# First layer of a two-layer hybrid decoder: token tiles loaded in turn with half the latent weights, rotary work behind the latents' norm

**Trace summary.** The page is one execution under the profiler, slowest core; times in us unless marked ns, Lnnn a source line. Parts: engine busy times, 40 slices in busy tenths (PEclk is TensorE's granted clock), DMA queues, the critical chain, the costliest instruction groups (busy, mean ns, idle before and its releaser), DMA issues.

```text
span 656.9 us, 9644 instructions
## 1 busy us (share of the span) xinstructions
PE 648.3 (99%) x3774; PEld 558.8 (85%) x3774; DVE 507.4 (77%) x729; ACT 432.2 (66%) x649; POOL 329.4 (50%) x196
## 2 busy tenths in 40 slices
PE   8999999999999999999999999999999999999997
PEld 6988887888888888888889879878888888888885
DVE  5997778749878768996488777886699778789933
ACT  6669886676766674654474789856776766664632
POOL 5443500288888885006841353004888888820091
PEclk9999999999999999999999999999999999999999
DMA  9972125675555555653387431165555555555411
GB/s 320 372 252 65 65 101 160 198 247 192 189 187 191 185 189 191 212 196 108 109 287 248 154 102 65 66 196 189 193 192 193 191 189 189 188 194 204 161 32 65
DMA packets 74606, 115.38 MB, mean 176 GB/s; under 512 B 2368, under 2 KB 58432, under 8 KB 74304
## 3 DMA queue, kind: packets, MB, share of 16 engines
q1 hardware_dynamic: 73408, 111.95, 51.0%
q10 hardware_dynamic: 1152, 2.81, 1.2%
HBM read 113.70 MB, written 1.05 MB: 175 GB/s over the span
## 4 chain that ended last, share of the span: by engine, by line
PE 94%; DVE 3%; DMA 1%; ACT 1%; issue 0%; POOL 0%; SPq 0%; DVEq 0%; ACTq 0%; POOLq 0%
PE ps L1580 24%; PE ps L1027 14%; PE ps L1029 14%; PE ps L1028 14%; PE ps L1582 12%; PE ps L1173 1%; PE ps L1079 1%; DMA raw<-w_in 1%; PE ps L1199 1%; PE ps L1439 1%; PE ps L1041 1%; PE ps L1114 1%; PE ps L1211 1%; DVE hn L2286 1%; PE ps L1640 1%; PE ps L1642 1%
## 5 line engine op out<-in xcount | busy, mean ns | idle before, releaser
L496 POOL TENSOR_TENSOR wl<-raw,wh 128x2048 fp32r<-128x2048 f32 (+1 forms) x58 | 259.0, 4468 | 155.9 <-DVE x L2275 90.5
L1580 PE MATMUL ps<-hT_hl,wh 128*128 128x512 f32 x688 | 238.6, 392 | 0.0
L627 ACT ACTIVATE wh<-raw 128x2048 fp32r<-128x2048 f32 (+1 forms) x100 | 180.5, 1808 | 49.9 <-DVE raw L2216 23.6
L1582 PE MATMUL ps<-hT_hl,wl 128*128 128x256 f32 x688 | 193.3, 281 | 0.0
L1580 PEld LDWEIGHTS ps<-hT_hl,wh 128*128 128x128 f32 x688 | 129.1, 188 | 28.2
L1582 PEld LDWEIGHTS ps<-hT_hl,wl 128*128 128x128 f32 x688 | 129.4, 188 | 0.0
L1027 PE MATMUL ps<-wh,hT_hl 128*128 128x512 f32 (+1 forms) x216 | 79.7, 369 | 0.0
L1029 PE MATMUL ps<-wh,hT_hl 128*128 128x512 f32 (+1 forms) x216 | 77.4, 358 | 0.0
L1028 PE MATMUL ps<-wl,hT_hl 128*128 128x512 f32 (+1 forms) x216 | 77.4, 358 | 0.0
L483 POOL TENSOR_SCALAR st<-st 128x2 f32<-128x2 f32 (+3 forms) x22 | 6.5, 294 | 114.0 <-ACT lat L702 62.2
L2175 DVE SCALAR_TENSOR_TENSOR pb<-ps,conv,pb 128x255 f32<-128x255 f32 (+1 forms) x96 | 39.5, 472 | 17.3 <-ACT pb L918 17.3
(11 more groups left out here) (362 smaller groups left out, 1281.5 us busy)
## 6 DMA issues: line engine op xcount, KB each, us to landing
raw<-w_up SPq DMA_DIRECT2D x44, 1024.0 KB, 5.1
raw<-w_down SPq DMA_DIRECT2D x22, 1024.0 KB, 4.9
raw<-w_in SPq DMA_DIRECT2D x16, 1024.0 KB, 9.7
raw<-w_o SPq DMA_DIRECT2D x6, 1024.0 KB, 4.9
raw<-ple_gate SPq DMA_DIRECT2D x6, 1024.0 KB, 4.8
raw<-w_in SPq DMA_DIRECT2D x4, 704.0 KB, 5.2
ng<-norm_gains ACTq DMA_DIRECT2D x2, 1024.0 KB, 6.7
raw<-w_o SPq DMA_DIRECT2D x4, 512.0 KB, 4.0
```

The lines of the kernel that those rows point to most:

```text
L496: pool.tensor_tensor(wl[:, slot, 0:n], raw[:, slot, 0:n], w_high(u)[:, 0:n].bitcast(F32), ALU.subtract).then_inc(done, 1)
L627: act.activation(w_high(u)[:, c:n], raw[:, slot, c:n], ACT.Copy).then_inc(h_made, 1)
L1580: pe.matmul(both, high[:, c], hU_all[:, k].rearrange("p a n -> p (a n)"), start=k == 0, stop=False, skip_group_check=True)
L1582: mm = pe.matmul(o, wl[:, slot, c], hU_h[:, k, :], start=False, stop=k == KT - 1, skip_group_check=True)
```

**Starting point.**

| what | value |
|---|---|
| median of 3 runs | 658.26 us (658.02 to 658.28) |
| profiled execution | 658.76 us, its span 656.9 us |
| busy over the span | PE 99%, DVE 77%, ACT 66%, POOL 50% |
| granted TensorE clock in the first 80 us | 1.00 of full speed |

**Task.**

```python
h = rms_norm(x, attn_norm[i])
proj = h @ w_in[i]                       # 1024 -> 2400 columns, four head groups
mla = proj[..., OFF_MLA:OFF_MLA + MLA_COLS]                 # 192 + 128 + 32 columns
c_q  = rms_norm(mla[..., :192], mla_q_norm[i])
c_kv = rms_norm(mla[..., 192:320], mla_kv_norm[i])
k_pe = mla[..., 320:]                                       # the shared rotary key
q_m  = (c_q @ mla_w_uq[i]).reshape(B, S, H, 96)
kv_m = (c_kv @ mla_w_ukv[i]).reshape(B, S, H, 128)
...                                      # heads normalised, rope() on the last 32 columns
# rope: ang = pos * inv_freq; x1*cos - x2*sin, x2*cos + x1*sin
```

**Modification.** It touches the first layer only. The second token tile of x is asked for after the first half of the latent weights instead of before it. TensorE transposes and projects tile 0 with that half before it turns to tile 1, and `latent_B` becomes `latent_B_highs_first`, which does the products that need only high parts first for tile 0. ScalarE and VectorE do their work on x by tile in the same manner. On VectorE the rotary angles are cut in two: the first part goes behind the low part of the SB queries, the rest (`rope_remainders`) behind the sums of the latents' squares; the widening of the roots (`roots_wide`) moves behind those sums too, and the rotary tables and the key's rotation move behind the norm of the latents, ahead of the low parts that the up-projections use. The two sines move on ScalarE from behind the SB queries to behind the rounding of `uq` and `ukv`.

```diff
-            for t in range(TT):
+            def load_x(t):
                 sp.dma_start(x[:, t, :], x_in[0, t * P:(t + 1) * P, :]).then_inc(x_landed[t], 16)
+            load_x(0)
...
                     load(rows(w_in, k, n)[:, :, c:c + w], u)
+                    if layer == 0 and u == M_MLA_A:
+                        load_x(1)
...
-                    act.dma_start(pos_i[:], positions).then_inc(pos_landed, 16)
-                    x_high(0, AT_START)
+                        if t == 0:
+                            act.dma_start(pos_i[:], positions).then_inc(pos_landed, 16)
+                            x_high(0, AT_START, (0, 1))
                     latent_high(pt_r, M_MLA_B, 0, "mla_high")
+                    x_high(0, AT_START, (2, 3))
                 high(M_SB_Q, halves="sbq_high")
...
-                if layer == 0:
-                    act.wait_ge(rope_arg, 1)
-                    for table, a in ((rope_s[:, :, 32:64], 0), (rope_c[:, :, 0:32], 64)):
-                        act.activation(table, tmp[:, a:a + 64].rearrange("p (t n) -> p t n", t=TT),
-                                       ACT.Sin).then_inc(rope_sin, 1)
...
                     act.activation(o[:], w[:], ACT.Copy).then_inc(F["up_high"], 1)
+                if layer == 0:
+                    act.wait_ge(rope_arg, 1)
+                    for table, a in ((rope_s[:, :, 32:64], 0), (rope_c[:, :, 0:32], 64)):
+                        act.activation(table, tmp[:, a:a + 64].rearrange("p (t n) -> p t n", t=TT),
+                                       ACT.Sin).then_inc(rope_sin, 1)
                 high(4)
...
+                def latent_B_highs_first(t):
+                    tok, o = slice(t * P, (t + 1) * P), ps[:, t, 0:MLA_COLS]
+                    def blocks(act, w, stop=False):
+                        for i in range(KT // 2):
+                            mm = pe.matmul(o, act[:, KT // 2 + i, tok],
+                                           w[:, i * MLA_COLS:(i + 1) * MLA_COLS], start=False,
+                                           stop=stop and i == KT // 2 - 1, skip_group_check=True)
+                        return mm
+                    pe.wait_ge(F["mla_high"], base["mla_high"] + 1)
+                    pe.wait_ge(F["xT_high"], base["xT_high"] + 2 * t + 2)
+                    blocks(hT_h, pt_r)
+                    if t == 0:
+                        pe.wait_ge(F["xT_low"], base["xT_low"] + 2)
+                        blocks(hT_l, pt_r)
+                        pe.wait_ge(F["mla_low"], base["mla_low"] + 1)
+                        blocks(hT_h, wl[:, M_MLA_B], stop=True)
+                    else:
+                        blocks(hT_h, wl[:, M_MLA_B])
+                        pe.wait_ge(F["xT_low"], base["xT_low"] + 4)
+                        blocks(hT_l, pt_r, stop=True).then_inc(w_used, 1)
...
-                    x_T(x, AT_START, None)
-                    project_tile(M_MLA_A, 0, (0, 1), 0, quarters=0)
-                    project_tile(M_MLA_A, 1, (0, 1), 0, quarters=0)
                     for t in range(TT):
-                        latent_B(t, False)
-                        latent_B(t, True)
+                        x_T(x, AT_START, None, quarters=(2 * t, 2 * t + 1))
+                        project_tile(M_MLA_A, t, (0, 1), 0, quarters=0)
+                    for t in range(TT):
+                        latent_B_highs_first(t)
...
                 rope_chained(ts(turns, turns, -MAGIC, None, ALU.add))
+
+            def rope_remainders():
+                angle, turns = tmp[:, 128:192], tmp[:, 192:256]
                 for part in TWO_PI:
...
-                    for k in range(4):
+                    for k in range(2):
                         turned(layer, k)
-                    x_low(0, AT_START)
+                    x_low(0, AT_START, (0, 1))
+                    for k in range(2, 4):
+                        turned(layer, k)
                     latent_low(wl[:, M_MLA_B], pt_r, M_MLA_B, 1, "mla_high", "mla_low")
+                    x_low(0, AT_START, (2, 3))
...
+                low(M_SB_Q, halves=True)
                 if layer == 0:
                     rope_angles()
-                low(M_SB_Q, halves=True)
...
-                if layer == 0:
-                    rope_tables()
+                if layer:
+                    roots_wide()
                 low(3)
...
                 sums_made(last, 1)
+                if layer == 0:
+                    roots_wide()
+                    rope_remainders()
...
+                if layer:
+                    key_rotation()
                 dve.wait_ge(F["roots"], base["roots"] + 3)
...
                     last.then_inc(F["lat_done"], 1)
+                if layer == 0:
+                    rope_tables()
+                    key_rotation()
                 dve.wait_ge(F["row_root"], base["row_root"] + 1)
```

More of the change, by code:

```diff
@@ L1959, in _, with roots_wide @@
                         x_low(0, AT_START, (k,))
+                low(M_SB_Q, halves=True)
                 if layer == 0:
                     rope_angles()
-                low(M_SB_Q, halves=True)
[L1963 to L1967, removed]
-                if layer == 0:
-                    rope_tables()
+                def roots_wide():
+                    dve.wait_ge(F["roots"], base["roots"] + 2)
+                    for t in range(TT):
+                        last = ts(tmp[:, 768 + t * P:768 + (t + 1) * P], neg_ones[:],
+                                  stat(ST_X + 6 + t), -1.0, ALU.mult, ALU.mult)
+                    last.then_inc(F["roots_wide"], 1)
+                if layer:
+                    roots_wide()
                 low(3)
@@ L1993, in rope32, with key_rotation @@
                     return tt(o, one, two, ALU.add)
[L1995 to L2000, removed]
+                def key_rotation():
+                    kp = tmp[:, 512:576].rearrange("p (t n) -> p t n", t=TT)
+                    chained(tt(kp, pr[:, 0, :, QR + KVR:MLA_COLS],
+                               sg[:, S_MLAK + NOPE:S_MLAK + QK].unsqueeze(1)
+                               .broadcast_to([P, TT, PE_DIM]), ALU.mult))
+                    chained(rope32(kpe[:], kp, [tmp[:, 576 + 64 * a:640 + 64 * a].rearrange(
+                        "p (t n) -> p t n", t=TT) for a in range(2)], [P, TT]))
+                if layer:
+                    key_rotation()
                 dve.wait_ge(F["roots"], base["roots"] + 3)
```

**Forecast.** VectorE, last to release the up-projections, was taken to decide: 14.5 + 16.0 + 0.4 = 30.9 us against 29.97, so 658.26 + 0.9 = 659.2 us, range 657.5 to 660.2.

**Outcome.** About level: a run takes 0.21% more time than it did.

The change made the kernel slower by 0.21%: 659.6 us (median of 9 runs) against 658.26 us, a ratio of 1.0021 with a 95% interval from 1.0012 to 1.0030. The profiled executions are 0.68 us apart (659.44 against 658.76 us) and their spans 0.8 us (657.7 against 656.9 us). The medians are 1.34 us apart: the traced execution of the kernel before took 0.50 us more than its median, and that of the kernel after 0.16 us less than its own, so the pair of traces shows less than the usual difference.

What follows compares the result with a forecast made beforehand.

Steps and rivals of the forecast that it cites:

- TensorE is busy for 99%, so early losses reach the end: Whole span: TensorE is busy for 99%, so a moment lost or won early in the first layer reaches the end almost whole.
- The earlier weights would bring TensorE 0.3 to 0.5 us at the SB queries: First layer's start: latent weights come about 1.3 us earlier, but the second tile's transposes leave only 0.3 to 0.5 us.
- VectorE would start the SB queries' low part near 14.5 us and need 16.0 us of work plus 0.4 us of waiting, to end at 30.9 us: VectorE up to the up-projections: 14.5 - 1.3 + 2.8 = 16.0 us of work; end near 30.9 us against 29.97.
- TensorE's wait would be 1.7 us, with the latents' norm 0.8 us earlier: Before the up-projections: TensorE finishes the keys near 29.3 us, then waits about 1.7 us for low parts; norm 0.8 us earlier.
- The other side, 657.7 us: Strongest contrary case: SB queries' weights land earlier, VectorE starts 1.5 us or more sooner, earlier latents come through: 657.7 us.

**Why the prediction was right, and which of its terms were off.**

The prediction was 659.2 us, 0.9 us slower than before; 659.6 us was measured. Its mechanism was right: TensorE waits longer for VectorE's low parts (what the rounding of the split operands leaves over) ahead of the latents' up-projections, because the rotary angles were put behind the start of its sequence and that start didn't come earlier by as much. That the end of VectorE's work was met within 0.2 us is in part luck, as shown below. The prediction held a time within 0.2% of the kernel before for more likely (0.55) than one slower by over 0.2% (0.30); the ratio of 1.0021 lies just beyond that line, and its interval, 1.0012 to 1.0030, on both sides of it.

The main cause of the outcome: VectorE finishes the low parts for the up-projections later, and TensorE waits for them. In the trace these low parts end at 30.70 us instead of 29.97, TensorE waits 1.39 us and starts the up-projections at 30.99 us instead of 30.23. TensorE has almost no idle time behind that point (it is busy for 621.6 of the 625 us from 31 to 656 us), so these 0.76 us are found again in the span, 657.7 against 656.9 us.

VectorE does the same work up to there in both kernels, in another order. The rotary angles, 2.8 us, moved from ahead of the SB queries' low part to behind it. That low part started only 1.52 us earlier, because the low parts of x's second tile (1.28 us, which had been made by 10.31 us) now stand ahead of it. The idle time that was filled gives back 0.8 us (1.30 us before, 0.47 after), GpSimd's tables add 0.3 us, as told below, and 0.7 us of delay is left.

The rotary tables and the key's rotation stood ahead of these low parts in both kernels; their new place behind the norm of the latents makes the norm early and the low parts no earlier. They are what can be taken out of the way: with both moved behind the low parts, the wait vanished, the low parts ended at 28.49 us and the kernel took 658.23 us instead of 659.6. Some 1.5 us of what this takes from ahead of the low parts is their own work, and 1.0 us is what GpSimd's gain tables, which start when the rotary tables are ready, cost beside it (with GpSimd's tables alone held back the low parts ended at 29.60 us).

**TensorE is busy for 99%, so early losses reach the end.** Right. In every kernel that was run the span followed the start of the up-projections: 29.86 us gave 656.5, 30.23 gave 656.9, 30.99 gave 657.7, 31.18 gave 657.9, 31.36 gave 658.1. The one with a start of 29.03 us and a new wait of 0.47 us behind it gave 656.3.

**The earlier weights would bring TensorE 0.3 to 0.5 us at the SB queries.** Too high. In the trace after the change TensorE began the SB queries at 17.06 us against 16.83 before. Its first tile took 3.03 us, and after the second tile's transposes it waited 0.44 us until VectorE had multiplied that tile by the norm's gain. In two other kernels with the same load order (tables and rotation behind the low parts; GpSimd's tables held back) the first tile took 2.60 us and the SB queries began near 16.64 us, so at most 0.2 us is won.

**VectorE would start the SB queries' low part near 14.5 us and need 16.0 us of work plus 0.4 us of waiting, to end at 30.9 us.** It started at 13.95 us, worked 16.3 us (16.75 less 0.47 idle) and ended at 30.70. The end was met in part by luck: the start came 0.55 us earlier than forecast, because the first half of the SB queries' weights was rounded by 13.91 us instead of 14.43 (VectorE was at the second tile's low parts of x until 13.93 us, which the forecast didn't count), and the work and the idle time together were 0.35 us longer. In the work itself errors of opposite sign nearly cancel. From start to start, the norm of the latents took 1.57 us where it had taken 2.17, the key's rotation 1.67 us where it had taken 0.95, and the low part of `ukv` 0.87 us where it had taken 0.73. All three go with GpSimd, whose gain tables had run beside the norm and now ran beside the rotation and the low parts of the up-projection weights. With those tables held back until the low parts were done, the rotation took 0.98 us and the kernel 658.55 us, where the kernel before took 658.5 on the same chip. So about 1 us of VectorE's time after the change is this overlap, which the prediction didn't see. But the change moved it rather than made it: the kernel before paid about 0.7 us for it (0.60 in the norm, 0.13 in `ukv`), and the difference, 0.2 to 0.3 us, is what the work came out above the 16.0 us.

The Trainium skill says in "SBUF — State Buffer", section "Who interferes with whom", that a VectorE instruction with two SBUF inputs contends with a GpSimd instruction that reads SBUF, and that what they share is an exclusive lock. The traces agree that they contend: with GpSimd's tables beside it, the rotation's multiplication by the cosines, which reads two operands from SBUF, took 0.40 us instead of 0.23, and GpSimd's 0.47 us operation took 2.47 us beside a VectorE subtraction of 2.29 us.

**TensorE's wait would be 1.7 us, with the latents' norm 0.8 us earlier.** It was 1.39 us, from 29.60 us, where the forecast had TensorE done with the keys near 29.3. The norm ended 1.9 us earlier than before, not 0.8, and TensorE no longer waited for it (0.46 us before). It was ready for the up-projections about 0.5 us earlier (29.60 against 30.11 us), and all of that was lost again in the wait for the low parts.

**The other side, 657.7 us, needed VectorE's sequence to start 1.5 us sooner and the earlier latents to come through.** The first came true (13.95 against 15.47 us), the second did not, because the up-projections wait last for the low parts (30.70 us) and not for the norm (24.76 us).

**What the rotary move left unsaid.** With the old rotary order and the new loads and tile order the kernel took 659.54 us: the second tile's low parts of x pushed the rotary angles back, and TensorE waited 1.64 us for the SB queries' low part. With the old loads and the new rotary order it took 659.53 us: VectorE stood idle for 0.89 us until the SB queries' weights were rounded, and TensorE waited 1.38 us for the low parts. Either part alone costs about 1 us, at a different wait, and both together cost 1.3 us, which the intervals don't tell apart from either; the rotary move takes away the wait that the load order makes, and makes one further on.

What stays open: the medians are 1.34 us apart, the traced executions 0.68 us, because the traced execution of the kernel before was 0.50 us slower than its median and that of the kernel after 0.16 us faster than its own. No trace shows what a usual execution of the kernel before does faster.

**What to carry to other kernels.**

When an engine off the critical path feeds it twice in short order, count its work up to the last of the two releases: here the norm of the latents came 1.9 us earlier, and the low parts behind it 0.7 us later. Small work that nothing needs soon (the rotated key is first read near 43 us) belongs behind the last operand that the busiest engine waits for, not ahead of it. And check what the moved work wakes on a third engine: the rotary tables release GpSimd, and what VectorE does next pays for it, the norm before the change, the key's rotation after it. Holding GpSimd back until the low parts were done won the 1 us back without moving VectorE's work.

**What the runs showed of the hardware that was not expected.**

VectorE's small operations on two operands in the on-chip memory took up to about twice their time while GpSimd worked on operands there: 0.40 instead of 0.23 us for 128x64 elements, 0.60 instead of 0.28 us for a pair of 128x32, 0.95 instead of 0.69 us for 128x512. It goes both ways, as GpSimd's 0.47 us operation stretched to 2.47 us beside VectorE. Nothing in the profile marks this as a wait: it shows only as a longer duration of the same shape.
